# Head norms of a hybrid decoder layer: folded squares and 64x64 products in one block on TensorE

## Chip, cores and metric

One Trainium2 chip, all 8 cores; each core computes one batch element, and no data passes between them. The time is the device time of the slowest core in microseconds.

## What is computed

For each batch element x (4096 x 1024, float32), cut to what matters here:

```python
xn = rms_norm(x, ln_g)
b_gate, c_gate, x_conv, g_conv, x_lru, g_lru = split(xn @ w_in)      # six parts of 1024 columns
y_conv = b_gate * causal_conv3(c_gate * x_conv)                      # 8 heads of 128 channels
y_conv = headwise_rms_norm(y_conv, 8) * silu(g_conv)
u = causal_conv4(x_lru) + bias                                       # 16 heads of 64 channels
r, i = sigmoid(u @ w_a + b_a), sigmoid(u @ w_i + b_i)                # per head, 64 x 64
a = exp(8 * r * log_sigmoid(lam)); h = scan(a, sqrt(1 - a*a) * (i * u))
y_lru = headwise_rms_norm(h, 16) * silu(g_lru)
out = rms_norm(x + concat(y_conv, y_lru) @ w_out, final_g)
```

headwise_rms_norm divides each head's channels by the root of their mean square, at each position: over 128 channels for a conv head, over 64 for an LRU head.

## The kernel before

The sequence is cut into 4 stretches of 1024 positions, and the 1024 channels of each mixer into 8 groups of 128. A **unit** u = 0 to 31 is one stretch and one channel group (one conv head, two LRU heads); channels lie on the 128 partitions, positions along the row. A projection is one of the six kinds (X and GL: input and gate of the LRU; XC, CC, BB, GC: input, C, B and gate of the conv) for one half of 512 positions: 8 matmuls of 128x128 by 512 columns that add up in one PSUM bank (proj, L447). A unit has 12 of them, in the order of ORDER (L27; ORDER0 and ORDER1 for units 0 to 8). They use banks 0 to 3 in turn: projection q waits until the engine that reads the bank of projection q - 4 is done (L436 to L444).

Output blocks of 128 rows (out_half, L519 to L541) are two halves of 16 matmuls. Unit u = 9 to 40 computes block u - 9; units 32 to 40 have no projections. From unit 9 on, so, TensorE's work in a unit is 12 projections, 2 output halves, the norm products and the gate products.

**Norms.** The sum of squares over a head's channels is a product with a matrix of ones, which leaves the sum on all its partitions. norm_conv (L500, the matmul is on L503) multiplies cY2, the squares of y_conv in bf16, by a full 128x128 of ones, norm_lru (L505, L508) multiplies lUH, the squares of h, by blk, two 64x64 blocks of ones: one matmul of 512 columns each for the two halves of the positions. The squares are made on ScalarE by sq_y (L738, at the end of the unit) and sq_h (L744, in the next unit, after the scan), one operation of 128x1024 each. The norms of unit u - 1 are done in unit u. ScalarE then takes logarithm and exponential (ln_c, exp_c, ln_l, exp_l; L750 to L769), and VectorE multiplies by gate and gain (final_c L967, final_l L975).

**Gates.** gate (L479) multiplies lUH, which at this time holds u in bf16, by the head's 64x64 matrices. From unit 9 on (by_block) these are eight 64x64 matmuls per unit (L494), two for each of R and I and each half; half 1 reads rows that cast_u has put in exchanged order (L921), so that all four 64x64 quadrants of the array are used. gate waits for v_U (the cast of half 0) and for half 1 for v_UX (the two exchanged casts).

Small products and output halves share banks 4 to 7 in the order of the list aux; aux_free waits for the reader of the use four places before.

Each engine runs one queue in a written order, and all engines are coupled by semaphores. In a unit from 9 to 31:

- TensorE (pe_program): projections 0, 1, 2; output half 0; both conv norms; projection 3; output half 1; both LRU norms; projections 4, 5, 6; the gates; projections 7 to 11.
- VectorE (dve_program): add_out of half 0 (L1040), gate_c, two taps of the width-4 convolution (tap_u, L908), add_out of half 1, the third tap, gate_l (L1001), cast_u (L918, L921), final_c, final_l, stat_out, the next input row block (mk_xn), iu (L980), mul_c twice (L929), tap_c, final_out, two more tap_c, mul_b twice (L949), drive (L986), scan (L994).
- ScalarE (act_program): copies and taps of X out of PSUM (L673, L683), sq_h, ln_c, exp_c, ln_l, one copy of XC, exp_l, silu_l, the Square of an output row block with its sum (square_row, L652, into junk), silu_c, tanh_r, silu_l, two tanh_i, the second XC copy, a Square of an input block, tanh_r, silu_c, mult (three operations), decay, sq_y.
- GpSimd: halo columns, the powers of the row norms, and the weight DMAs. SyncE: DMAs of rows and transposes.

Of the kernel before, what the change touches and what calls it, by code (L numbers as in the profile page):

```python
# [41 lines left out]
def build_program(NM=4):  # L42
# [32 lines left out]
    xn = [sb("xn%d" % i, [128, D], BF16) for i in range(2)]  # L75
    junk = sb("junk", [128, D], BF16)
    st_i = [sb("sti%d" % i, [128, 4], F32) for i in range(8)]
# [31 lines left out]


    w_stage = dict(zip(FIRST, (l3, l4, l5[1], cSG[1], l2[1])))

# [4 lines left out]

    (a_X, a_U, a_XC, a_SL, a_SC, a_TR, a_TI, a_A, a_A2, a_Y2, a_LM, a_M, a_LC, a_RC, a_H2, a_LL, a_RL, a_SQ, a_par, a_g, a_LI, a_RI, a_XT) = (
        sem("a_" + k) for k in ("X", "U", "XC", "SL", "SC", "TR", "TI", "A", "A2", "Y2", "LM", "M", "LC", "RC", "H2", "LL",
                                "RL", "SQ", "par", "g", "LI", "RI", "XT"))  # L120

    a_last, v_last, a_end, v_end, d_end = (sem(k) for k in ("a_last", "v_last", "a_end", "v_end", "d_end"))

    (v_U, v_UX, v_CX, v_CV, v_Y, v_YM, v_NC, v_IU, v_DR, v_H, v_HM, v_NL, v_IS, v_XN, v_XT, v_O, v_OS, v_F, v_par, v_gw) = (
        sem("v_" + k) for k in ("U", "UX", "CX", "CV", "Y", "YM", "NC", "IU", "DR", "H", "HM", "NL", "IS", "XN", "XT", "O",
                                "OS", "F", "par", "gw"))

# [59 lines left out]
    def by_block(u):  # L187

        return u >= 9

    def order_of(u):
        return ORDER0 if u == 0 else ORDER1 if u <= 8 else ORDER
# [7 lines left out]
    for u in range(NU + 9):  # L200
        if out_of(u) is not None:
            aux.append(("O", 2 * out_of(u)))
        if 1 <= u <= NU:
            aux += [("NC", 2 * u - 2), ("NC", 2 * u - 1)]
        if out_of(u) is not None:
            aux.append(("O", 2 * out_of(u) + 1))
        if 1 <= u <= NU:
            aux += [("NL", 2 * u - 2), ("NL", 2 * u - 1)]
        if u < NU:
            aux += [("R", 2 * u), ("R", 2 * u + 1), ("I", 2 * u), ("I", 2 * u + 1)]  # L210
# [10 lines left out]
    for u in range(NU + 8):  # L221
        if out_of(u) is not None:
            squares.append(("out", out_of(u)))
        if u + 9 < NG:
            squares.append(("in", u + 9))
    sq_at = {use: n for n, use in enumerate(squares)}

    PW = lambda j, k: PAR[:, j, k:k + 1]
# [271 lines left out]
    def norm_conv(h, u, i):  # L500
        b = aux_free(h, "NC", 2 * u + i)
        h.wait_ge(a_Y2, u + 1)
        h.matmul(bank[b], lhsT=ones[:], rhs=cY2[:, half(i)], start=True, stop=True).then_inc(e_NC, 1)  # L503

    def norm_lru(h, u, i):  # L505
        b = aux_free(h, "NL", 2 * u + i)
        h.wait_ge(a_H2, u + 1)
        h.matmul(bank[b], lhsT=blk[:], rhs=lUH[:, half(i)], start=True, stop=True).then_inc(e_NL, 1)  # L508

# [33 lines left out]
    def pe_program(h):  # L543
# [10 lines left out]
        for u in range(NU + 9):  # L554
# [45 lines left out]
            if out_of(u) is not None and out_of(u) not in (NG - 8, NG - 7):  # L600
                out_half(h, out_of(u), 0)
            if u == 1:
                h.wait_ge(d_nrm, 32)
            if u == NU:
                out_half(h, NG - 8, 0, "early")
            if 1 <= u <= NU:
                norm_conv(h, u - 1, 0)
                norm_conv(h, u - 1, 1)
            if 1 <= u < NU:
                proj(h, u, 3)  # L610
            if out_of(u) is not None and out_of(u) not in (NG - 8, NG - 7):
                out_half(h, out_of(u), 1)
            if 1 <= u <= NU:
                norm_lru(h, u - 1, 0)
                norm_lru(h, u - 1, 1)
            if u < NU:
                proj(h, u, 4)
                proj(h, u, 5)
# [17 lines left out]
    def square_row(h, way, g):  # L636
# [3 lines left out]
        if way == "in":  # L640
            buf, s, v = xin_of(g)
            h.wait_ge(s, v)
            if g >= 8:
                h.wait_ge(v_XN, g - 7)
            acc = st_i[g % 8]
        else:
            buf = xr_of(g)[0][:]
            h.wait_ge(v_O, 2 * g + 2)
            if g >= 2:
                h.wait_ge(v_F, g - 1)  # L650
            acc = st_o[g % 2]
        h.activation(out=junk[:], in_=buf, func=AF.Square, accum_out=acc[:, 0:1]).then_inc(a_SQ, 1)  # L652

# [21 lines left out]
    def tap_x(h, u, i):  # L675
# [3 lines left out]
        if u >= 2 and i == 0:  # L679
            h.wait_ge(a_H2, u - 1)  # L680
            h.wait_ge(v_HM, u - 1)
            h.wait_ge(p_HS, u - 1)
# [3 lines left out]
    def copy_xc(h, u, i):  # L686
        h.wait_ge(e_proj["XC"], 2 * u + i + 1)
        if u >= 1 and i == 0:
            h.wait_ge(v_YM, u)
            h.wait_ge(a_Y2, u)  # L690
        h.activation(out=cB[:, half(i)], in_=pbank(u, "XC", i), func=AF.Copy).then_inc(a_XC, 1)
# [46 lines left out]
    def sq_y(h, u):  # L738
        h.wait_ge(v_Y, 2 * u + 2)
        if u >= 1:  # L740
            h.wait_ge(e_NC, 2 * u)
        h.activation(out=cY2[:], in_=cB[:], func=AF.Square).then_inc(a_Y2, 1)

    def sq_h(h, u):  # L744
        h.wait_ge(v_H, u + 1)
        h.wait_ge(e_I, 2 * u + 2)
        h.activation(out=lUH[:], in_=l2[u % 2][:], func=AF.Square).then_inc(a_H2, 1)

# [336 lines left out]
    def dve_program(h):  # L1085
# [26 lines left out]
        for u in range(NU + 9):  # L1112
# [22 lines left out]
            if u == 0:  # L1135
# [120 lines left out]
```

## Time and profile before

| | |
|---|---|
| time, median of 3 runs | 968.13 us (967.7 to 968.37) |
| profiled execution, slowest core (core 7), span | 968.1 us |
| spans of the eight cores in it | 965.2 to 968.1 us |
| TensorE busy | 947.6 us, 98% |
| VectorE busy | 773.1 us, 80% |
| ScalarE busy | 761.7 us, 79% |
| GpSimd busy | 146.0 us, 15% |

The profiled execution is recorded by its span from the first to the last instruction, and no time of its own stands beside that span; it agrees with the median of the runs to 0.03 us. In the profile, PE is TensorE's matmuls, PEld its weight loads, DVE VectorE, ACT ScalarE, POOL GpSimd. Ends of matmuls are modelled (each is shown longer than the distance to the next), so that the start of the next group says more than a duration.

### The profile page before, as it was taken

Reading aid. Unit: us, or ns where it says so; the run is one execution under the profiler, and the core shown is the slowest. Engines: PE = TensorE matmul, PEld = TensorE weight load, DVE = VectorE, ACT = ScalarE, POOL = GpSimd, SP = SyncE. Lnnn points to the kernel's source line nnn. Section 1 sums busy time; section 2 is a strip of 40 time slices with the busy share of each in tenths; the row PEclk is TensorE's granted clock in tenths of the full one; section 3 lists DMA queues with packets and bytes.
Section 4 is the critical chain, followed back from the end, with each engine's and each line's share of the span. In section 5 each row is a group of like instructions: output and inputs, shape, how many; then the busy total and the mean of one; then the engine's idle time right before and its main releaser. Section 6 shows DMA issues by size and latency. Waiting matters only on the chain.

```text
span 968.1 us, 16378 instructions; the slowest of 8 cores (965.2 to 968.1 us)
## 1 busy us (share of the span) xinstructions
PE 947.6 (98%) x4560; PEld 427.4 (44%) x4560; DVE 773.1 (80%) x825; ACT 761.7 (79%) x1053; POOL 146.0 (15%) x274
## 2 busy tenths in 40 slices
PE   5999999999999999999999999999999999999997
PEld 3444444444444444444444444444444444444443
DVE  4699999998888878888878888878877877877644
ACT  5699999998877778877778877778777778777522
POOL 1222222221111111121111111111000011000000
PEclk9999999999999999999999999999999999999999
DMA  8787676777445565445565445554234453330342
GB/s 264 157 153 146 126 134 134 132 151 150 94 108 115 109 142 132 100 108 119 111 142 124 102 112 115 115 120 97 72 84 88 109 109 83 73 86 22 110 174 109
DMA packets 47464, 114.48 MB, mean 118 GB/s; under 512 B 28177, under 2 KB 28305, under 8 KB 43538
## 3 DMA queue, kind: packets, MB, share of 16 engines
q0 software_dynamic: 6624, 53.48, 32.8%
q1 hardware_dynamic: 40322, 59.59, 19.8%
q8 instruction: 41, 0.67, 0.3%
q14 instruction: 45, 0.37, 0.1%
q10 hardware_dynamic: 432, 0.37, 0.1%
HBM read 143.83 MB, written 16.78 MB: 166 GB/s over the span
## 4 chain that ended last, share of the span: by engine, by line
PE 95%; DMA 1%; ACT 1%; issue 1%; DVE 0%; SPq 0%; POOL 0%; ACTq 0%; DVEq 0%; POOLq 0%
PE ps L447 67%; PE ps L539 23%; PE ps L508 1%; PE ps L503 1%; DMA Y<-x 1%; PE ps L494 1%; PE ps L497 1%; ACT junk L652 0%; SPq L249 0%; PE ps L460 0%; POOL sti L344 0%; DVE cB L943 0%; ACT l L736 0%; ACT sti L658 0%; DVE cB L949 0%
## 5 line engine op out<-in xcount | busy, mean ns | idle before, releaser
L447 PE MATMUL ps<-xnT,wbuf 128*128 128x512 bf16 x3056 | 677.9, 379 | 0.9 <-ACT l L683 0.5
L447 PEld LDWEIGHTS ps<-xnT,wbuf 128*128 128x128 bf16 x3056 | 296.9, 98 | 365.8 <-issue 12.7
L539 PE MATMUL ps<-wout,Y 128*128 128x512 bf16 x1024 | 229.0, 379 | 0.0
L539 PEld LDWEIGHTS ps<-wout,Y 128*128 128x128 bf16 x1024 | 100.2, 98 | 120.8
L908 DVE SCALAR_TENSOR_TENSOR l<-l,PAR,l 128x1024 f32<-128x1024 f32 x96 | 123.0, 1281 | 10.2 <-ACT l L683 3.7
L1040 DVE TENSOR_TENSOR xr<-ps,xr 128x512 f32<-128x512 f32 x56 | 38.5, 690 | 89.0 <-PE ps L539 89.0
L764 ACT ACTIVATE l<-ps,epsb 128x512 f32<-128x512 f32 x64 | 42.1, 696 | 73.0 <-PE ps L508 73.0
L349 POOL TENSOR_TENSOR sto<-sto,mhalf 128x1 f32<-128x1 f32 x31 | 30.5, 985 | 375.3 <-DVE sto L1012 375.3
L943 DVE SCALAR_TENSOR_TENSOR cB<-cA,PAR,cB 128x1024 f32<-128x1024 f32 x64 | 82.1, 1282 | 6.3 <-POOL cA L371 3.0
L994 DVE TENSOR_TENSOR_SCAN l<-l,HS 128x1024 f32<-128x1024 f32 x32 | 75.2, 2351 | 7.2 <-DVE l L986 7.2
L754 ACT ACTIVATE cA<-ps,epsb 128x512 f32<-128x512 f32 x64 | 40.5, 687 | 31.5 <-PE ps L503 31.5
L703 ACT ACTIVATE cSG<-ps 128x512 f32<-128x512 f32 x64 | 38.2, 596 | 28.5 <-PE ps L447 28.3
L980 DVE SCALAR_TENSOR_TENSOR l<-l,l 128x1024 f32<-128x1024 f32 x32 | 39.1, 1223 | 24.3 <-ACT l L718 24.3
L652 ACT ACTIVATE junk<-xin 128x1024 bf16<-128x1024 f32 x28 | 30.6, 1094 | 22.9 <-DVE xin L1040 22.9
L710 ACT ACTIVATE l<-ps,PAR 128x512 f32<-128x512 f32 x64 | 45.1, 706 | 2.0 <-PE ps L497 2.0
L683 ACT ACTIVATE l<-ps,PAR 128x512 f32<-128x512 f32 x64 | 46.3, 776 | 0.0
L344 POOL TENSOR_TENSOR sti<-sti,mhalf 128x1 f32<-128x1 f32 x24 | 28.7, 1198 | 115.1 <-DVE sti L1006 115.1
L986 DVE TENSOR_TENSOR l<-l 128x1024 f32<-128x1024 f32 x32 | 39.1, 1221 | 6.1 <-ACT l L730 5.0
L949 DVE TENSOR_TENSOR cB<-ps,cB 128x512 f32<-128x512 f32 x64 | 41.2, 685 | 3.2
L697 ACT ACT_TABLE_LOAD x32 | 41.1, 1283 | 3.4 <-PE ps L447 2.9
L929 DVE TENSOR_TENSOR cA<-ps,cB 128x512 f32<-128x512 f32 x64 | 41.7, 682 | 1.0 <-PE ps L447 0.9
L967 DVE SCALAR_TENSOR_TENSOR Y<-cSG,PAR,cA 128x1024 bf16<-128x1024 f32 x32 | 41.0, 1282 | 0.7
(95 smaller groups left out, 1044.8 us busy)
## 6 DMA issues: line engine op xcount, KB each, us to landing
wbuf<-w_in_r POOLq DMA_DIRECT2D x30, 1536.0 KB, 14.0
xin<-x SPq DMA_DIRECT2D x28, 512.0 KB, 4.2
xr<-x SPq DMA_DIRECT2D x28, 512.0 KB, 13.1
out<-xr SPq DMA_DIRECT2D x27, 512.0 KB, 3.0
Y<-x SPq DMA_DIRECT2D x8, 512.0 KB, 11.6
wout<-w_out_r POOLq DMA_DIRECT2D x8, 512.0 KB, 15.0
l<-w_in_r SPq DMA_DIRECT2D x4, 512.0 KB, 14.0
out<-xin SPq DMA_DIRECT2D x4, 512.0 KB, 2.7
```

The lines of the kernel that those rows point to most:

```text
L447: last = h.matmul(b, lhsT=wbuf[s][:, kk, k, :], rhs=xnT[m % 2][:, k, half(i)], start=(k == 0), stop=(k == NK - 1))
L539: last = h.matmul(bank[b], lhsT=y_block(m, t, c), rhs=wout[:, c, half(i)], start=(c == 0), stop=(c == 15))
L683: h.activation(out=l2[u % 2][:, half(i)], in_=pbank(u, "X", i), func=AF.Identity, scale=PW(j, P_LW + 3), bias=PW(j, P_LB)).then_inc(a_U, 1)
L697: h.activation(out=l5[u % 2][:, half(i)], in_=pbank(u, "GL", i), func=AF.Silu).then_inc(a_SL, 1)
L710: h.activation(out=l3[:, half(i)], in_=bank[abank("R", n)], func=AF.Tanh, scale=0.5, bias=PW(u % 8, P_BAH)).then_inc(a_TR, 1)
L764: h.activation(out=l4[:, half(i)], in_=bank[abank("NL", n)], func=AF.Ln, scale=1.0 / 64, bias=epsb[:]).then_inc(a_LL, 1)
L908: h.scalar_tensor_tensor(out=b[:], in0=l1[:, 3 - k:TS + 3 - k], scalar=PW(j, P_LW + 3 - k), in1=b[:], op0=ALU.mult, op1=ALU.add).then_inc( ...
L929: h.tensor_tensor(out=cA[:, 2 + i * H:2 + (i + 1) * H], in0=pbank(u, "CC", i), in1=cB[:, half(i)], op=ALU.mult).then_inc(v_CX, 1)
L943: h.scalar_tensor_tensor(out=cB[:], in0=cA[:, 2 - k:TS + 2 - k], scalar=PW(j, P_CW + 2 - k), in1=cB[:], op0=ALU.mult, op1=ALU.add).then_in ...
L949: h.tensor_tensor(out=cB[:, half(i)], in0=pbank(u, "BB", i), in1=cB[:, half(i)], op=ALU.mult).then_inc(v_Y, 1)
L967: h.scalar_tensor_tensor(out=y_of(m, 0, j), in0=tiles8(cSG[u % 2][:]), scalar=PW(j, P_CG), in1=tiles8(cA[:, 0:TS]), op0=ALU.mult, op1=ALU. ...
L994: h.tensor_tensor_scan(out=l2[u % 2][:], data0=l3[:], data1=l4[:], initial=HS[:, j:j + 1], op0=ALU.mult, op1=ALU.add).then_inc(v_H, 1)
```

## The change

From unit 8 on (quartered), in the numbering of the unit whose norms they are:

- sq_y makes four Squares of 64 rows by 512 columns instead of one of 128x1024. cS1 (in the memory of cY2, as float32) and cS2 (a new tile, in whose memory junk now lies) hold them so that rows 0 to 63 belong to half 0 and rows 64 to 127 to half 1, and channel c stands over channel c + 64.
- fold, a new operation, first in VectorE's unit, adds cS1 and cS2 into cFO (bf16, 128x512).
- norm_conv is two 64x64 products of 512 columns for each half, on cFO.
- sq_h makes three Squares, with half 1 in exchanged rows; norm_lru is two 64x64 products for each half.
- On TensorE both norms stand together, after projection 3 and before projection 4, and output half 1 comes after projection 4. The order of aux follows.
- Further waits: fold for the squares and the conv norms of the unit before, square_row for fold.

The diff without the lines that declare the semaphores a_YS, a_HX and v_FO:

```diff
@@ -73,7 +73,8 @@
     xin = [sb("xin%d" % i, [128, D], F32) for i in range(2)]
     xr = [sb("xr%d" % i, [128, D], F32) for i in range(2)]
     xn = [sb("xn%d" % i, [128, D], BF16) for i in range(2)]
-    junk = sb("junk", [128, D], BF16)
+    cS2 = sb("cS2", [128, H], F32)
+    cFO = sb("cFO", [128, H], BF16)
     st_i = [sb("sti%d" % i, [128, 4], F32) for i in range(8)]
     st_o = [sb("sto%d" % i, [128, 4], F32) for i in range(2)]
     mhalf = sb("mhalf", [128, 1], F32)
@@ -108,6 +109,9 @@
     x_first = [Y[:, g, :, :, :].rearrange("p a b t -> p (a b t)").bitcast(F32) for g in range(8)]
 
 
+    junk = cS2[:].bitcast(BF16)
+    cS1 = cY2[:].bitcast(F32)
+
     w_stage = dict(zip(FIRST, (l3, l4, l5[1], cSG[1], l2[1])))
 
     sem = lambda name: es.enter_context(nc.semaphore(name))
...
@@ -188,6 +192,10 @@
 
         return u >= 9
 
+    def quartered(v):
+
+        return v >= 8
+
     def order_of(u):
         return ORDER0 if u == 0 else ORDER1 if u <= 8 else ORDER
 
@@ -202,9 +210,11 @@
             aux.append(("O", 2 * out_of(u)))
         if 1 <= u <= NU:
             aux += [("NC", 2 * u - 2), ("NC", 2 * u - 1)]
+        if 1 <= u <= NU and quartered(u - 1):
+            aux += [("NL", 2 * u - 2), ("NL", 2 * u - 1)]
         if out_of(u) is not None:
             aux.append(("O", 2 * out_of(u) + 1))
-        if 1 <= u <= NU:
+        if 1 <= u <= NU and not quartered(u - 1):
             aux += [("NL", 2 * u - 2), ("NL", 2 * u - 1)]
         if u < NU:
             aux += [("R", 2 * u), ("R", 2 * u + 1), ("I", 2 * u), ("I", 2 * u + 1)]
@@ -224,6 +234,14 @@
         if u + 9 < NG:
             squares.append(("in", u + 9))
     sq_at = {use: n for n, use in enumerate(squares)}
+
+    def squares_in(v):
+
+        last = max(sq_at[("out", v - 9)] if v >= 9 else 0, sq_at[("in", v + 9)] if v + 9 < NG else 0)
+        return last + 1
+
+    def rows_of(two):
+        return slice(two * 64, (two + 1) * 64)
 
     PW = lambda j, k: PAR[:, j, k:k + 1]
     half = lambda i: slice(i * H, (i + 1) * H)
@@ -499,12 +517,30 @@
 
     def norm_conv(h, u, i):
         b = aux_free(h, "NC", 2 * u + i)
+        if quartered(u):
+            h.wait_ge(v_FO, u - 7)
+            last = None
+            for two in range(2):
+                last = h.matmul(bank[b][rows_of(two), :], lhsT=ones[rows_of(i), 0:64], rhs=cFO[rows_of(i), :],
+                                start=True, stop=True)
+            last.then_inc(e_NC, 1)
+            return
         h.wait_ge(a_Y2, u + 1)
         h.matmul(bank[b], lhsT=ones[:], rhs=cY2[:, half(i)], start=True, stop=True).then_inc(e_NC, 1)
 
     def norm_lru(h, u, i):
         b = aux_free(h, "NL", 2 * u + i)
         h.wait_ge(a_H2, u + 1)
+        if quartered(u):
+            if i == 1:
+                h.wait_ge(a_HX, 2 * (u - 7))
+            last = None
+            for two in range(2):
+                rows = rows_of(two ^ i)
+                last = h.matmul(bank[b][rows_of(two), :], lhsT=ones[rows, 0:64], rhs=lUH[rows, half(i)],
+                                start=True, stop=True)
+            last.then_inc(e_NL, 1)
+            return
         h.matmul(bank[b], lhsT=blk[:], rhs=lUH[:, half(i)], start=True, stop=True).then_inc(e_NL, 1)
 
     def transposes(h, g):
@@ -599,22 +635,22 @@
                         out_half(h, g, 1, part)
             if out_of(u) is not None and out_of(u) not in (NG - 8, NG - 7):
                 out_half(h, out_of(u), 0)
-            if u == 1:
-                h.wait_ge(d_nrm, 32)
             if u == NU:
                 out_half(h, NG - 8, 0, "early")
+            if 1 <= u < NU:
+                proj(h, u, 3)
             if 1 <= u <= NU:
                 norm_conv(h, u - 1, 0)
                 norm_conv(h, u - 1, 1)
+                norm_lru(h, u - 1, 0)
+                norm_lru(h, u - 1, 1)
             if 1 <= u < NU:
-                proj(h, u, 3)
+                proj(h, u, 4)
             if out_of(u) is not None and out_of(u) not in (NG - 8, NG - 7):
                 out_half(h, out_of(u), 1)
-            if 1 <= u <= NU:
-                norm_lru(h, u - 1, 0)
-                norm_lru(h, u - 1, 1)
             if u < NU:
-                proj(h, u, 4)
+                if u == 0:
+                    proj(h, u, 4)
                 proj(h, u, 5)
                 proj(h, u, 6)
                 if u == 0:
@@ -642,6 +678,8 @@
             h.wait_ge(s, v)
             if g >= 8:
                 h.wait_ge(v_XN, g - 7)
+            if g >= 18:
+                h.wait_ge(v_FO, g - 17)
             acc = st_i[g % 8]
         else:
             buf = xr_of(g)[0][:]
@@ -649,7 +687,8 @@
             if g >= 2:
                 h.wait_ge(v_F, g - 1)
             acc = st_o[g % 2]
-        h.activation(out=junk[:], in_=buf, func=AF.Square, accum_out=acc[:, 0:1]).then_inc(a_SQ, 1)
+            h.wait_ge(v_FO, min(g + 1, NU - 8))
+        h.activation(out=junk, in_=buf, func=AF.Square, accum_out=acc[:, 0:1]).then_inc(a_SQ, 1)
 
     def rstd_in(h, g):
 
@@ -678,6 +717,8 @@
         h.wait_ge(e_proj["X"], 2 * u + i + 1)
         if u >= 2 and i == 0:
             h.wait_ge(a_H2, u - 1)
+            if quartered(u - 2):
+                h.wait_ge(a_HX, 2 * (u - 9))
             h.wait_ge(v_HM, u - 1)
             h.wait_ge(p_HS, u - 1)
         h.activation(out=l2[u % 2][:, half(i)], in_=pbank(u, "X", i), func=AF.Identity, scale=PW(j, P_LW + 3),
@@ -687,7 +728,9 @@
         h.wait_ge(e_proj["XC"], 2 * u + i + 1)
         if u >= 1 and i == 0:
             h.wait_ge(v_YM, u)
-            h.wait_ge(a_Y2, u)
+            h.wait_ge(a_Y2, min(u, 8))
+            if quartered(u - 1):
+                h.wait_ge(a_YS, 4 * (u - 8))
         h.activation(out=cB[:, half(i)], in_=pbank(u, "XC", i), func=AF.Copy).then_inc(a_XC, 1)
 
     def silu_l(h, u, i):
@@ -737,6 +780,16 @@
 
     def sq_y(h, u):
         h.wait_ge(v_Y, 2 * u + 2)
+        if quartered(u):
+            h.wait_ge(e_NC, 16)
+            if u >= 9:
+                h.wait_ge(v_FO, u - 8)
+            for i in range(2):
+                h.activation(out=cS1[rows_of(i), :], in_=cB[rows_of(i), half(i)], func=AF.Square).then_inc(a_YS, 1)
+            h.wait_ge(a_SQ, squares_in(u))
+            for i in range(2):
+                h.activation(out=cS2[rows_of(i), :], in_=cB[rows_of(1 - i), half(i)], func=AF.Square).then_inc(a_YS, 1)
+            return
         if u >= 1:
             h.wait_ge(e_NC, 2 * u)
         h.activation(out=cY2[:], in_=cB[:], func=AF.Square).then_inc(a_Y2, 1)
@@ -744,6 +797,12 @@
     def sq_h(h, u):
         h.wait_ge(v_H, u + 1)
         h.wait_ge(e_I, 2 * u + 2)
+        if quartered(u):
+            h.activation(out=lUH[:, half(0)], in_=l2[u % 2][:, half(0)], func=AF.Square).then_inc(a_H2, 1)
+            for two in range(2):
+                h.activation(out=lUH[rows_of(1 - two), half(1)], in_=l2[u % 2][rows_of(two), half(1)],
+                             func=AF.Square).then_inc(a_HX, 1)
+            return
         h.activation(out=lUH[:], in_=l2[u % 2][:], func=AF.Square).then_inc(a_H2, 1)
 
     def ln_c(h, u, i):
@@ -948,6 +1007,12 @@
         h.wait_ge(v_CV, 3 * u + 3)
         h.tensor_tensor(out=cB[:, half(i)], in0=pbank(u, "BB", i), in1=cB[:, half(i)], op=ALU.mult).then_inc(v_Y, 1)
 
+    def fold(h, u):
+
+        h.wait_ge(a_YS, 4 * (u - 7))
+        h.wait_ge(e_NC, 2 * u)
+        h.tensor_tensor(out=cFO[:], in0=cS1, in1=cS2[:], op=ALU.add).then_inc(v_FO, 1)
+
     def gate_c(h, u):
         g = cSG[u % 2]
         h.wait_ge(v_Y, 2 * u + 2)
@@ -1153,6 +1218,8 @@
                 drive(h, u)
                 scan(h, u)
                 continue
+            if u <= NU:
+                fold(h, u - 1)
             if out_of(u) is not None:
                 add_out(h, out_of(u), 0)
             if 1 <= u <= NU:
```

## Rows read from the trace of the kernel before

**Rows 1.** Busy us of PE, PEld, DVE, ACT, POOL, then clock, DMA share, GB/s; one unit.

```profile
510.90:540.10 29.20, 29.20 (x141) 13.00 (x140) 24.06 (x27) 23.56 (x33) 4.64 (x8) 1.00 0.51 117
```

**Rows 2.** The page's chain that ended last, by engine.

```profile
PE 95%; DMA 1%; ACT 1%; issue 1%; DVE 0%; SPq 0%; POOL 0%; ACTq 0%; DVEq 0%; POOLq 0%
```

**Rows 3.** TensorE's timeline, one unit: start us, us, engine, line, what, count.

```profile
499.70 0.59 PE L503 MATMUL ps<-cY,ones 128*128 128x512 bf16 x2
500.13 1.89 PE L447 MATMUL ps<-xnT,wbuf 128*128 128x512 bf16 x8
501.86 3.62 PE L539 MATMUL ps<-wout,Y 128*128 128x512 bf16 x16
505.31 0.59 PE L508 MATMUL ps<-lUH,blk 128*128 128x512 bf16 x2
505.74 5.34 PE L447 MATMUL ps<-xnT,wbuf 128*128 128x512 bf16 x24
511.01 0.40 PE L494 MATMUL ps<-lUH,gw 64*64 64x512 bf16 x2
511.02 0.40 PE L494 MATMUL ps<-lUH,gwx 64*64 64x512 bf16 x2
...
511.57 13.99 PE L447 MATMUL ps<-xnT,wbuf 128*128 128x512 bf16 x64
```

**Rows 4.** Line 494, the gate products with gw, in the whole run.

```profile
L494 PE MATMUL ps<-lUH,gw x92: 376/388/400, 248.6 to 890.2; 64*64 64x512 bf16 x92
```

**Rows 5.** VectorE's timeline of the same unit; in brackets idle before and releaser.

```profile
500.04 0.69 DVE L1040 TENSOR_TENSOR xr<-ps,xr 128x512 f32<-128x512 f32 x1 [2.45 <-PE ps L539]
...
505.58 0.69 DVE L1040 TENSOR_TENSOR xr<-ps,xr 128x512 f32<-128x512 f32 x1 [1.14 <-PE ps L539]
506.19 1.28 DVE L908 SCALAR_TENSOR_TENSOR l<-l,PAR,l 128x1024 f32<-128x1024 f32 x1
507.38 1.22 DVE L1001 TENSOR_TENSOR l<-l 128x1024 f32<-128x1024 f32 x1
508.52 0.42 DVE L918 CAST lUH<-l 128x512 bf16<-128x512 f32 x1
508.97 0.88 DVE L921 CAST lUH<-l 64x512 bf16<-64x512 f32 x2
...
514.25 1.23 DVE L980 SCALAR_TENSOR_TENSOR l<-l,l 128x1024 f32<-128x1024 f32 x1 [0.64 <-ACT l L718]
515.39 1.28 DVE L929 TENSOR_TENSOR cA<-ps,cB 128x512 f32<-128x512 f32 x2
...
524.38 2.35 DVE L994 TENSOR_TENSOR_SCAN l<-l,HS 128x1024 f32<-128x1024 f32 x1 [0.24 <-DVE l L986]
```

**Rows 6.** VectorE's timeline in the start-up.

```profile
20.67 1.28 DVE L1027 SCALAR_TENSOR_TENSOR xn<-Y,sti,lng 128x1024 bf16<-128x1024 f32 x1 [1.21 <-ACT sti L661]
```

**Rows 7.** TensorE's timeline in the start-up.

```profile
22.09 0.61 PE L515 MATMUL ps<-idb,xn 128*128 128x128 bf16 x8 [1.89 <-DVE xn L1027]
```

**Rows 8.** ScalarE's timeline of the same unit.

```profile
500.23 1.27 ACT L754 ACTIVATE cA<-ps,epsb 128x512 f32<-128x512 f32 x2 [1.14 <-PE ps L503]
...
523.70 1.04 ACT L742 ACTIVATE cY<-cB 128x1024 bf16<-128x1024 f32 x1
524.65 1.06 ACT L673 ACTIVATE l<-ps 128x512 f32<-128x512 f32 x2
...
526.93 1.06 ACT L747 ACTIVATE lUH<-l 128x1024 bf16<-128x1024 f32 x1
```

**Rows 9.** Busy time in stretches of the start-up; the clock stands behind POOL.

```profile
28.00:30.00 2.00, 1.92 (x17) 1.84 (x18) 0.20 (x1) 1.59 (x3) 1.70 (x4) 0.50 1.05 287
30.00:32.00 2.00, 2.00 (x7) 0.75 (x6) 1.89 (x3) 0.00 (x0) 0.00 (x0) 0.69 1.07 157
```

**Rows 10.** TensorE's timeline after the last projection.

```profile
905.67 0.59 PE L503 MATMUL ps<-cY,ones 128*128 128x512 bf16 x2
```

**Rows 11.** VectorE's timeline there.

```profile
903.28 2.35 DVE L994 TENSOR_TENSOR_SCAN l<-l,HS 128x1024 f32<-128x1024 f32 x1 [0.24 <-DVE l L986]
```

More of the change, by code:

```diff
@@ L116, in build_program @@
     e_R, e_I, e_NC, e_NL, e_T, e_O, e_g = (sem("e_" + k) for k in ("R", "I", "NC", "NL", "T", "O", "g"))
-    (a_X, a_U, a_XC, a_SL, a_SC, a_TR, a_TI, a_A, a_A2, a_Y2, a_LM, a_M, a_LC, a_RC, a_H2, a_LL, a_RL, a_SQ, a_par, a_g, a_LI, a_RI, a_XT) = (
+    (a_X, a_U, a_XC, a_SL, a_SC, a_TR, a_TI, a_A, a_A2, a_Y2, a_LM, a_M, a_LC, a_RC, a_H2, a_LL, a_RL, a_SQ, a_par, a_g, a_LI, a_RI, a_XT, a_YS, a_HX) = (
         sem("a_" + k) for k in ("X", "U", "XC", "SL", "SC", "TR", "TI", "A", "A2", "Y2", "LM", "M", "LC", "RC", "H2", "LL",
-                                "RL", "SQ", "par", "g", "LI", "RI", "XT"))
+                                "RL", "SQ", "par", "g", "LI", "RI", "XT", "YS", "HX"))
     a_last, v_last, a_end, v_end, d_end = (sem(k) for k in ("a_last", "v_last", "a_end", "v_end", "d_end"))
-    (v_U, v_UX, v_CX, v_CV, v_Y, v_YM, v_NC, v_IU, v_DR, v_H, v_HM, v_NL, v_IS, v_XN, v_XT, v_O, v_OS, v_F, v_par, v_gw) = (
+    (v_U, v_UX, v_CX, v_CV, v_Y, v_YM, v_NC, v_IU, v_DR, v_H, v_HM, v_NL, v_IS, v_XN, v_XT, v_O, v_OS, v_F, v_par, v_gw, v_FO) = (
         sem("v_" + k) for k in ("U", "UX", "CX", "CV", "Y", "YM", "NC", "IU", "DR", "H", "HM", "NL", "IS", "XN", "XT", "O",
-                                "OS", "F", "par", "gw"))
+                                "OS", "F", "par", "gw", "FO"))
     (p_one, p_ini, p_gw, p_HX, p_HL, p_HA, p_HC, p_HS, p_PI, p_PO) = (
```

## Prediction

> **What bounds the kernel now.** I read the busy time of one steady unit first (units 9 to 31 each hold twelve projections and the two halves of one output block). In its 29.20 us TensorE is busy for all of it at full granted clock, VectorE for 24.06 and ScalarE for 23.56 [rows 1]. The chain that ended last is TensorE for 95% [rows 2]. So a change gains what it takes from TensorE's stream and loses what it makes TensorE wait; work on the other engines costs nothing until TensorE stands before its result.
>
> Next, TensorE's timeline of one unit [rows 3]. The second output half, sixteen 512-column products, runs from 501.86 to 505.31: 0.2156 us each. Two conv norm products take 499.70 to 500.13, two LRU ones 505.31 to 505.74: 0.43 each, 0.86 a unit. The eight 64x64 gate products are the model for the new block. The 24 products from 505.74 should end at 505.74 + 24 x 0.2156 = 510.91; the gates start at 511.01 and the next projection at 511.57, so a gate block costs 0.66: two waves of four (0.43) and 0.1 at either edge. There are 23 such blocks (92 products with gw, four a unit), the first at 248.6, the last at 890.2 [rows 4]: 641.6 / 22 = 29.16 us a unit.
>
> Last, VectorE's timeline [rows 5], for what the reader must see is an order: add of the first output half, gate_c, two taps, add of the **second** half, third tap, gate_l, the casts into lUH that the gates multiply, then the rest. It stood idle 2.45 us before the first add and 1.14 before the second, both times for TensorE.
>
> **The change part by part.**
>
> *The norms on TensorE.* Four full products (0.86) go, one block of eight 64x64 ones comes. Bounds: 0.43 (two waves, no edges) and eight one after another, 8 x 0.216 + 0.2 = 1.93. I take the gate block's 0.66, since all four quadrants are used twice there too: a gain of 0.20 a unit. In [rows 3] the four products of the first gate wave start at 511.01 and 511.02, and two of them write the two halves of one bank from different row groups. The Trainium skill, TensorEngine Tiling (Array Packing), "Gotcha 1: PSUM Pressure", says different row tiles cannot access one PSUM bank at the same time. By that rule the LRU pairs would serialize; by the rows they do not, and I go by the rows, keeping it as a rival.
>
> *The order on TensorE.* It was: out half 0, conv norms, projection 3, out half 1, LRU norms, projections 4, 5, 6, gates. It becomes: out half 0, projection 3, norm block, projection 4, out half 1, projections 5, 6, gates. Between the end of out half 1 and the gates lay the LRU norms and 24 products, 511.01 - 505.31 = 5.70 us. Now 16 products and the edge lie there: 3.45 + 0.10 = 3.55.
>
> What must happen in this time on VectorE is not moved. From the end of out half 1 (505.31): its add starts 0.27 later at 505.58, tap at 506.19, gate_l at 507.38, casts at 508.52 and 508.97, the last over at 508.97 + 0.88 = 509.85 [rows 5]. That is 4.54. From a VectorE end to the matmul it releases: xn written from 20.67 to 21.95 [rows 6], transposes at 22.09 [rows 7], so 0.14. The exchanged gate products (gate, i = 1, waits v_UX) can start 4.68 after out half 1. Before, that left 5.70 - 4.68 = 1.02 of slack. Now TensorE is there after 3.55 and stands **1.13 us in every unit**. The first gate product can go ahead (its own cast is over 0.9 earlier), but the other six and all that follows are behind the wait. VectorE cannot catch up from one unit to the next: it waits for out half 1 itself, with idle time before the add growing to about 3 us.
>
> Net per unit: +1.13 - 0.20 = +0.93; counted as a loop, 4.68 + gates from that point (0.56) + 112 products (24.15) + norm block 0.66 = 30.05 against 29.16, +0.89. I take **+0.91**, 23 times: **+20.9**. Bounds: the release may cost 0 to 0.3, the block 0.43 to 1.93; apart from full serialization +0.6 to +1.3 a unit.
>
> *ScalarE.* sq_y goes from one 128x1024 Square (523.70 to the next start at 524.65 [rows 8]) to four of 512 columns on 64 rows; not in the trace, nearest are pairs of 128x512 copies, 0.95 from start to the next group [rows 8], so 0.48 each, at least 0.25 if cost went with rows and at most 0.6: +1.0. sq_h goes from one to three: +0.5. It is covered: sq_h ended at 526.93 + 1.06 = 527.99, ScalarE then waited for the conv norms, as it did 1.14 before 500.23 [rows 8], and these now come a projection (1.73) later. Its wait for the LRU norms goes, so after the block it runs ahead of before. Projection 4's bank was copied long ago. Nothing reaches TensorE.
>
> *fold, first on VectorE in each unit.* A 128x512 f32 add, like the 0.69 of the output add [rows 5]; bounds 0.4 to 0.8. The scan starts at 524.38 and takes 2.35; the squares end at 523.70 + 1.9 = 525.6, before the scan is over. It takes 0.7 of the 2.45 idle before the unit's first add. Without that cover it would come once a unit on TensorE, +16.
>
> *Banks.* The norm block's fourth bank needs the add of out half 0: 0.27 + 0.69 + 0.14 = 1.10 after that half, against 1.73 of projection 3. Out half 1 needs ln_c's first half, which ends some 0.7 after 500.23 where the norms began at 499.70: 1.4 with the release, against 0.66 + 1.73. The closest is projection 10, which takes CC's bank: VectorE's casts to iu took 514.25 - 509.85 - 0.64 idle = 3.76, then 1.14 to mul_c at 515.39, 0.7 to its end, 0.14 to TensorE: 5.74 after the casts, 5.60 after the delayed gates. TensorE comes there 0.56 + 24 x 0.2156 = 5.73 after them. Slack 0.1: costed at nothing, up to 0.3 in the range. DMAs and SyncE's and GpSimd's queues keep their order; transfers have a longer unit. junk and cS1/cS2 share memory, but the waits on v_FO and a_SQ are met a few us early.
>
> *Unit 32*, the end of the norms. The slot of its conv norms is 905.67 [rows 10], in the times of the kernel before. The scan runs 903.28 to 905.63 [rows 11]; fold only then, to 906.2, so the conv products start at 906.36. sq_h can start at 905.77, its third part ends at about 907.3, so the last two 64x64 products start at 907.46 and the next product at 907.77. Before: 905.67 + 0.86 = 906.53. **+1.2** (0.5 to 2.5). The rest of the tail is output products with the last norms needed some 9 us later.
>
> **Sum** against the profiled span 968.1 (the median of the runs, 968.13, is the same number within 0.03, so nothing is added around it): 968.1 + 20.9 + 1.2 = **990.2 us**.
>
> **Rivals.**
> *Gates not delayed (faster).* If the path from out half 1 to the exchanged casts were 3.55 us or less instead of 4.68, the stall would vanish and 0.20 x 23 be gained, less 1.2 in unit 32: 968.1 - 4.6 + 1.2 = 964.7. The place is the wait on v_UX. For it: VectorE is idle 5 us a unit, and only 82% busy. Against: this idle time lies ahead of the second add, and all five operations after it have their rows. At about 3.70 it would be a tie. I give 6% to faster, 2% to the tie at about 968.
>
> *Small products serialize.* The mechanism is that products of different row groups wait for each other on a bank: two more waves in the LRU half, +0.43 x 24 = +10: 1000.5. All eight in series: +1.27 x 24 = +30: 1021. The norm block's order (row group 0 twice, then 1 twice) differs from the gates', which is for it; the gates' 0.66 is against. 6%. By the page's rule named above the time would be the 1000.5.
>
> *The granted clock falls.* TensorE now stands once a unit. In the start-up, after waits such as the 1.89 of [rows 7] with short work between, the clock was 0.50 (the 1.2 GHz level) from 28 to 30 us and 0.69 in the mean of the next two [rows 9]: 1.0 + 0.6 = 1.6 us lost. Once in each of 23 units that is +37: 1027. Against: here a single gap of 1.1 stands in 30 us of dense products. 5%.
>
> *The change does not do what it says*: the diff switches all norms from unit 8 on; I see no way.
>
> **How the numbers follow.** Forecast 81%: 990.2, own range 984 to 998 from the bounds of release, bank slack and unit 32. Serialization 6%, clock 5%, faster 6%, tie 2%. The 8-in-10 range takes the forecast's range, and reaches to the milder serialization above and a smaller stall below: 982 to 1001. A change under 0.2% (2 us) can't be told from none here. Faster 0.06, same 0.02, slower 0.92.
>
> **What would show it.** In the profile after: a unit of about 30.05 us; a wait of VectorE-released gates on TensorE, about 1.1 us a unit behind the 64-row casts; VectorE's idle time before the second output add risen from 1.14 to about 3 us, and before the first add fallen; a norm block of about 0.66 with ScalarE's 3.1 us wait for the LRU norms gone; full granted clock. The forecast is wrong if gates follow projection 6 without a gap, if the norm block takes over 1 us, or if the gap stands elsewhere, such as before projection 10.

## The result

The changed kernel takes 1003.03 us (median of 4 runs, 1002.67 to 1004.05), the kernel before 968.25 us in the same session; the ratio is 1.0354 (95% interval 1.0342 to 1.0366). Here and below, executions in which one die of the chip ran at a lower granted clock and took longer are left out. The forecast was slower, 990.2 us with a range of 982 to 1001: the direction and the place were right, and the size was 13 us short, 2 us outside the range.

One stretch of 31 us of the changed kernel, columns as in [rows 1], and its chain by engine, as in [rows 2]:

```profile
600.00:631.00 31.00, 30.30 (x148) 13.25 (x147) 25.06 (x28) 26.40 (x39) 4.91 (x8) 1.00 0.53 115
```

```profile
PE 83%; DVE 6%; issue 6%; ACT 1%; DMA 1%; DVEq 1%; SPq 0%; POOL 0%; ACTq 0%; POOLq 0%
```

TensorE, which had been busy for all of its time, stands 0.7 us in 31 even by modelled ends, at full granted clock; the chain lies 12 points less on TensorE, and VectorE and issue have 6% each. ScalarE is busy for 26.4 of the 31 us and VectorE for 25.1; neither is a bound.

TensorE's timeline of one unit, to be read against [rows 3]:

```profile
542.18 1.89 PE L465 MATMUL ps<-xnT,wbuf 128*128 128x512 bf16 x8
544.00 0.41 PE L524 MATMUL ps<-cFO,ones 64*64 64x512 bf16 x4
544.25 0.39 PE L540 MATMUL ps<-lUH,ones 64*64 64x512 bf16 x4
544.56 1.90 PE L465 MATMUL ps<-xnT,wbuf 128*128 128x512 bf16 x8
546.30 3.62 PE L575 MATMUL ps<-wout,Y 128*128 128x512 bf16 x16
549.75 3.62 PE L465 MATMUL ps<-xnT,wbuf 128*128 128x512 bf16 x16
553.53 0.40 PE L512 MATMUL ps<-lUH,gw 64*64 64x512 bf16 x2 [0.16 <-DVE lUH L977]
554.43 0.40 PE L512 MATMUL ps<-lUH,gwx 64*64 64x512 bf16 x2 [0.50 <-DVE lUH L980]
554.66 0.40 PE L512 MATMUL ps<-lUH,gw 64*64 64x512 bf16 x2
555.26 0.40 PE L512 MATMUL ps<-lUH,gwx 64*64 64x512 bf16 x2 [0.19 <-issue]
555.60 13.99 PE L465 MATMUL ps<-xnT,wbuf 128*128 128x512 bf16 x64
```

The norm block fills the slot from 543.91 (542.18 + 8 x 0.2156) to 544.56: 0.65. Output half 1 ends at 549.75. The first exchanged gate pair starts at 554.43, **4.68 us later, the forecast to the digit**; its slot was at 553.30. What was not forecast comes behind it: the last pair starts 0.60 after the pair before it, where one wave is 0.23, and from the exchanged pair to the next projection it is 1.17 where [rows 3] have 0.55.

VectorE's timeline there, against [rows 5]:

```profile
540.09 0.67 DVE L1014 TENSOR_TENSOR cFO<-cY,cS 128x512 bf16<-128x512 f32 x1
...
550.02 0.69 DVE L1105 TENSOR_TENSOR xr<-ps,xr 128x512 f32<-128x512 f32 x1 [3.10 <-PE ps L575]
...
552.96 0.42 DVE L977 CAST lUH<-l 128x512 bf16<-128x512 f32 x1
553.41 0.88 DVE L980 CAST lUH<-l 64x512 bf16<-64x512 f32 x2
```

The idle time before the second output add grew from 1.14 to 3.10 us, and the add starts 0.27 after output half 1, the casts end at 553.41 + 0.88 = 554.29. VectorE waits for TensorE and then TensorE for VectorE, in each unit. fold takes 0.67 in time that was idle. The waits of TensorE's gate line, from the table of waits (us in total, times, longest):

```profile
PEld ps L512 <- issue: 40.2, 70, 0.8
...
PE ps L512 <- DVE lUH L980: 11.6, 23, 0.5
```

The modelled matmul ends make the second row look small: 0.5 us a unit where the slot was missed by 1.13. And the weight loads of the gates behind the wait:

```profile
554.40 0.14 PEld L512 LDWEIGHTS ps<-lUH,gwx 64*64 64x64 bf16 x2 [0.77 <-issue]
554.63 0.14 PEld L512 LDWEIGHTS ps<-lUH,gw 64*64 64x64 bf16 x2
555.23 0.14 PEld L512 LDWEIGHTS ps<-lUH,gwx 64*64 64x64 bf16 x2 [0.46 <-issue]
```

They come one pair at a time, at 554.40, 554.63 and 555.23. In the kernel before, the loads of all four gate pairs start within 0.04 us, and the same row of the table of waits is a quarter as large:

```profile
511.01 0.11 PEld L494 LDWEIGHTS ps<-lUH,gw 64*64 64x64 bf16 x2 [0.42 <-issue]
...
511.05 0.11 PEld L494 LDWEIGHTS ps<-lUH,gwx 64*64 64x64 bf16 x2
...
PEld ps L494 <- issue: 9.7, 23, 0.4
```

From the third gate pair of unit 9 (248.66) to that of unit 31 (921.50) there are 672.8 / 22 = 30.58 us a unit, against 29.15 from the same pairs before. The 1.17 of this unit is the largest; over the run it is 1.01 to 1.17, with a mean of 1.06.

ScalarE, against [rows 8]:

```profile
537.04 1.27 ACT L788 ACTIVATE cY<-cB 64x512 f32<-64x512 f32 x2
538.33 1.28 ACT L791 ACTIVATE cS<-cB 64x512 f32<-64x512 f32 x2
...
541.92 0.65 ACT L801 ACTIVATE lUH<-l 128x512 bf16<-128x512 f32 x1
542.59 1.28 ACT L803 ACTIVATE lUH<-l 64x512 bf16<-64x512 f32 x2
544.57 1.26 ACT L813 ACTIVATE cA<-ps,epsb 128x512 f32<-128x512 f32 x2 [0.69 <-PE ps L524]
```

The four Squares of sq_y take 2.6 us, where 0.95 was, the three of sq_h 1.95 where 1.06 was: 0.64 for each of 64 rows by 512 columns, more than the 0.48 of the 128-row copies from which the forecast took it, and hardly less than the one Square of 128 rows by 512 (L801, 0.67 from start to start). It is hidden, as forecast: ScalarE still stands 0.69 us before the conv norms.

The end of the norms, against [rows 10]:

```profile
930.97 6.64 PE L575 MATMUL ps<-wout,Y 128*128 128x512 bf16 x30
938.12 0.65 PE L524 MATMUL ps<-cFO,ones 64*64 64x512 bf16 x4 [0.52 <-DVE cFO L1014]
...
939.62 0.40 PE L540 MATMUL ps<-lUH,ones 64*64 64x512 bf16 x2 [0.62 <-ACT lUH L803]
940.34 55.84 PE L575 MATMUL ps<-wout,Y 128*128 128x512 bf16 x258 [0.31 <-ACT cA L813]
```

From the first output product to the start of half 1 it is 940.34 - 930.97 = 9.37 us; before it was 30 x 0.2156 + 0.86 = 7.33. Unit 32 costs 2.0 us more.

### The profile page after: what moved, and what is told of

Same layout as the page of the kernel before. It is cut to its first block, busy times and chain, and to the rows that moved or that the text cites. A ratio compares the mean times of both kernels' runs of the same rounds, so it can differ in the third digit from the quotient of the medians.

```text
span 1001.9 us, 16923 instructions; the slowest of 8 cores (1000.6 to 1001.9 us)
## 1 busy us (share of the span) xinstructions
PE 964.8 (96%) x4656; PEld 429.6 (43%) x4656; DVE 787.2 (79%) x849; ACT 821.0 (82%) x1173; POOL 152.9 (15%) x274
## 4 chain that ended last, share of the span: by engine, by line
PE 83%; DVE 6%; issue 6%; ACT 1%; DMA 1%; DVEq 1%; SPq 0%; POOL 0%; ACTq 0%; POOLq 0%
PE ps L465 57%; PE ps L575 21%; DVE l L967 3%; PE ps L512 2%; DVE lUH L980 1%; DMA Y<-x 1%; PE ps L524 1%; PE ps L515 1%; PE ps L540 0%; ACT cS L691 0%; DVE cB L1002 0%; PE ps L544 0%; DVE lUH L977 0%; PE ps L529 0%; SPq L267 0%
## 5 line engine op out<-in xcount | busy, mean ns | idle before, releaser
L761 ACT ACTIVATE l<-ps,PAR 128x512 f32<-128x512 f32 x64 | 40.5, 686 | 38.0 <-DVE Y L1040 38.0
L753 ACT ACTIVATE l<-ps,PAR 128x512 f32<-128x512 f32 x64 | 44.2, 692 | 26.8 <-PE ps L512 24.7
L691 ACT ACTIVATE cS<-xin 128x1024 bf16<-128x1024 f32 x28 | 30.1, 1077 | 24.0 <-DVE xin L1105 24.0
L400 POOL COPY HS<-l 128x1 f32<-128x1 f32 x32 | 19.7, 616 | 176.8 <-DVE l L1059 176.8
L724 ACT ACTIVATE l<-ps,PAR 128x512 f32<-128x512 f32 x64 | 46.5, 783 | 0.0
L988 DVE TENSOR_TENSOR cA<-ps,cB 128x512 f32<-128x512 f32 x64 | 41.8, 683 | 1.0 <-PE ps L465 0.9
```

Source lines behind the costliest of these rows:

```text
L724: h.activation(out=l2[u % 2][:, half(i)], in_=pbank(u, "X", i), func=AF.Identity, scale=PW(j, P_LW + 3), bias=PW(j, P_LB)).then_inc(a_U, 1)
L753: h.activation(out=l3[:, half(i)], in_=bank[abank("R", n)], func=AF.Tanh, scale=0.5, bias=PW(u % 8, P_BAH)).then_inc(a_TR, 1)
L761: h.activation(out=l4[:, half(i)], in_=bank[abank("I", n)], func=AF.Tanh, scale=0.5, bias=PW(u % 8, P_BIH)).then_inc(a_TI, 1)
L988: h.tensor_tensor(out=cA[:, 2 + i * H:2 + (i + 1) * H], in0=pbank(u, "CC", i), in1=cB[:, half(i)], op=ALU.mult).then_inc(v_CX, 1)
```

## The experiments

All run beside the kernel before, with the ratio to it and its 95% interval. Two theories stand against each other. **Order**: the new place of output half 1 puts TensorE before casts that cannot be earlier. **Form**: the 64x64 products, fold and ScalarE's extra Squares cost what was lost. A second pair is on the 0.5 us that the forecast missed: **issue** (what stands behind a wait that held TensorE's queue is sent out one by one, and each further wait costs) against **array** (waves of small products out of step).

### e1_add_behind_casts: the wait taken away on VectorE

```diff
-            if out_of(u) is not None:
+            if out_of(u) is not None and u >= NU:
                 add_out(h, out_of(u), 1)
...
             if u < NU:
                 cast_u(h, u)
+                add_out(h, out_of(u), 1)
```

> The changed kernel, but VectorE adds the second output half behind the casts of lUH instead of ahead of the third tap (units 9 to 31). If the order is the cause (TensorE's gates wait for casts that stand behind an add that waits for an output half which now ends one projection later), the 1.1 us wait of the gates goes, and with it the late gate products behind it: 28.96 us a unit (29.16 less 0.20 of the norm block), in all 968.1 - 4.6 + 2.0 (unit 32 as measured) = 965.5 us. If the 64x64 products, the folding or ScalarE's extra 1.8 us a unit are the cause, it stays above 990.

Measured: 966.74 us, ratio 0.9976 (0.9966 to 0.9986). TensorE's and VectorE's timelines:

```profile
532.90 3.62 PE L465 MATMUL ps<-xnT,wbuf 128*128 128x512 bf16 x16
536.45 0.40 PE L512 MATMUL ps<-lUH,gw 64*64 64x512 bf16 x2
536.46 0.40 PE L512 MATMUL ps<-lUH,gwx 64*64 64x512 bf16 x2
536.69 0.38 PE L512 MATMUL ps<-lUH,gw 64*64 64x512 bf16 x2
...
537.01 13.99 PE L465 MATMUL ps<-xnT,wbuf 128*128 128x512 bf16 x64
```

```profile
532.98 0.87 DVE L980 CAST lUH<-l 64x512 bf16<-64x512 f32 x2
533.88 0.69 DVE L1105 TENSOR_TENSOR xr<-ps,xr 128x512 f32<-128x512 f32 x1
```

The casts now end at 532.98 + 0.87 = 533.85, ahead of the gates' slot; both gate pairs start together at 536.45, the whole block takes the 0.56 of before, and from unit 9 to 31 it is 28.95 us a unit. One operation moved within one engine's queue gives back some 36 us. The change as it was made, with all its small products and its ScalarE work, is faster than the kernel before once the casts don't stand behind the add. That is the order theory's result, and the late gate products went with the wait. The gain on the kernel before is small, 0.24%, but its interval lies below 1.

### e3_order_alone: full products in the new order

The edit is to the kernel before:

```diff
+            if 1 <= u < NU:
+                proj(h, u, 3)
             if 1 <= u <= NU:
                 norm_conv(h, u - 1, 0)
                 norm_conv(h, u - 1, 1)
+                norm_lru(h, u - 1, 0)
+                norm_lru(h, u - 1, 1)
             if 1 <= u < NU:
-                proj(h, u, 3)
+                proj(h, u, 4)
             if out_of(u) is not None and out_of(u) not in (NG - 8, NG - 7):
                 out_half(h, out_of(u), 1)
-            if 1 <= u <= NU:
-                norm_lru(h, u - 1, 0)
-                norm_lru(h, u - 1, 1)
             if u < NU:
-                proj(h, u, 4)
+                if u == 0:
+                    proj(h, u, 4)
```

The list aux follows this order from unit 9 on.

> The kernel before with full products, only in the new order on TensorE, with the banks in that order. Order theory: the wait of 1.13 and the late gate products (0.6) stay, and nothing is gained: 4.68 + 1.17 + 24.15 + 0.86 = 30.86 us a unit, 968.1 + 23 x 1.70 + 0.9 in unit 32 = 1008 us, slower than the changed kernel. If form or extra work is the cause: 968 to 970 us.

Measured: 1006.66 us, ratio 1.0387 (1.0367 to 1.0408). TensorE's gates:

```profile
526.31 0.40 PE L496 MATMUL ps<-lUH,gwx 64*64 64x512 bf16 x2 [0.51 <-DVE lUH L925]
526.55 0.40 PE L496 MATMUL ps<-lUH,gw 64*64 64x512 bf16 x2
526.99 0.40 PE L496 MATMUL ps<-lUH,gwx 64*64 64x512 bf16 x2
527.33 13.99 PE L449 MATMUL ps<-xnT,wbuf 128*128 128x512 bf16 x63
```

The pattern is the changed kernel's: the last pair 0.44 behind the one before, 1.02 from the exchanged pair to the projection. With no small norm product at all the order alone costs more than the change does: 30.77 us a unit against 30.58.

### e2_small_products_old_order: small products in the old order

The edit undoes the change's diff of pe_program and of aux and keeps the rest:

```diff
-            if 1 <= u < NU:
-                proj(h, u, 3)
             if 1 <= u <= NU:
                 norm_conv(h, u - 1, 0)
                 norm_conv(h, u - 1, 1)
+            if 1 <= u < NU:
+                proj(h, u, 3)
+            if out_of(u) is not None and out_of(u) not in (NG - 8, NG - 7):
+                out_half(h, out_of(u), 1)
+            if 1 <= u <= NU:
                 norm_lru(h, u - 1, 0)
                 norm_lru(h, u - 1, 1)
-            if 1 <= u < NU:
+            if u < NU:
                 proj(h, u, 4)
-            if out_of(u) is not None and out_of(u) not in (NG - 8, NG - 7):
-                out_half(h, out_of(u), 1)
-            if u < NU:
-                if u == 0:
-                    proj(h, u, 4)
```

> The changed kernel with fold and 64x64 products, but in the order of before on TensorE (conv norms ahead of projection 3, LRU norms behind output half 1). Order theory: each group of four 64x64 products costs one wave and two edges, 0.22 + 0.2 = 0.42, as much as the two full products it replaces, the gates do not wait, unit 32 costs 0.6 more: 968 to 969 us. If form or extra work is the cause: 990 to 1003 us.

Measured: 969.96 us, ratio 1.0013 (1.0001 to 1.0024). TensorE's timeline around the conv norms:

```profile
525.89 3.62 PE L573 MATMUL ps<-wout,Y 128*128 128x512 bf16 x16
529.44 0.41 PE L522 MATMUL ps<-cFO,ones 64*64 64x512 bf16 x4
529.78 1.90 PE L463 MATMUL ps<-xnT,wbuf 128*128 128x512 bf16 x8
```

Output half 0 ends at 525.89 + 3.45 = 529.34, four small products later it is 529.78: 0.44, where the two full ones took 0.43. The single wave saves 0.22 and its two edges take it back. A unit takes 29.18 us against 29.15, and unit 32, from its first output product to the one behind the LRU norms, 11.63 against 10.79. So the form costs 1.5 us in all, and it gains only when one block holds eight products, as in the new order. The Trainium skill, TensorEngine Tiling (Array Packing), section "Key Properties", says that a change of tiling mode drains TensorE; the 0.1 at either edge (the first small product starts at 529.44 for a slot at 529.34) agrees.

### e5_full_products_add_behind: what the small products are worth

e3_order_alone with VectorE's edit of e1_add_behind_casts, no other:

```diff
-            if out_of(u) is not None:
+            if out_of(u) is not None and u >= NU:
                 add_out(h, out_of(u), 1)
...
             if u < NU:
                 cast_u(h, u)
+                add_out(h, out_of(u), 1)
```

> The new order on TensorE and VectorE's add of the second output half behind the casts, with the full products of before (no fold, no 64x64 norms). What differs from e1_add_behind_casts is then the small products alone. If they give what the gate block suggested, 0.20 us a unit less 1.1 in unit 32, this lies at 29.16 us a unit and 968.1 + 0.9 = 969.0 us, some 2 to 3 us above e1_add_behind_casts. If the small products give nothing and the gain there came from the order, it lies at e1's 966.7.

Measured: 970.36 us, ratio 1.0012 (1.0002 to 1.0022), against 0.9976 for e1_add_behind_casts. A unit takes 29.15 us against 28.95 there. The small products are worth about 0.36% or 3.5 us in all, as 23 x 0.20 - 1.0 = 3.6 says; the 1.0 is unit 32, which takes 9.37 us up to its second output half in one and 8.36 in the other.

### e4_gate_waits_once and e7_four_more_waits: the price of a wait behind the wait

Every gate product's helper waits again for what the one before it has waited for. One kernel takes four such repeated waits away from the pairs behind the exchanged one (and one ahead of it), the other adds four to the last pair:

```diff
# e4_gate_waits_once
-        h.wait_ge(v_U, 4 * u + 4)
+        if not by_block(u) or (gi, i) == (0, 0):
+            h.wait_ge(v_U, 4 * u + 4)
         if by_block(u):
-            if i == 1:
+            if i == 1 and gi == 0:
                 h.wait_ge(v_gw, 4)
                 h.wait_ge(v_UX, 2 * (u - 8))
# e7_four_more_waits
             if i == 1:
                 h.wait_ge(v_gw, 4)
                 h.wait_ge(v_UX, 2 * (u - 8))
+                if gi == 1:
+                    for _ in range(2):
+                        h.wait_ge(v_gw, 4)
+                        h.wait_ge(v_UX, 2 * (u - 8))
```

> The changed kernel, in which the gates wait for v_U, v_gw and v_UX only once, ahead of the first product that needs each (the later products of the same queue come behind it anyway). If the last gate pair is late (0.5 to 0.6 us behind the pair before it, where 0.23 is one wave) because waits and products have still to be issued one by one after the queue stood, this takes away four of the six waits behind the first exchanged pair: some 0.3 us a unit, 995 to 997 us. If the array itself is the cause (waves of 64x64 products out of step after the first product went ahead), it stays at 1003 us.

> The changed kernel with four more waits, all long met, ahead of the last gate pair. The issue theory: each wait behind the point where the queue stood costs about 0.10 us (four fewer gave 30.64 - 30.25 = 0.39 us a unit), so 31.04 us a unit and 1012 us. If the last pair is late for another reason and e4_gate_waits_once gained by chance of phase: 1003 us, or less than 3 us more.

Measured: e4_gate_waits_once 996.67 us, ratio 1.0282 (1.0264 to 1.0301); e7_four_more_waits 1016.0 us, ratio 1.0496 (1.0472 to 1.052). The gates of e4_gate_waits_once, then those of e7_four_more_waits:

```profile
249.75 0.40 PE L513 MATMUL ps<-lUH,gwx 64*64 64x512 bf16 x2 [0.50 <-DVE lUH L981]
249.88 0.40 PE L513 MATMUL ps<-lUH,gw 64*64 64x512 bf16 x2
250.00 0.40 PE L513 MATMUL ps<-lUH,gwx 64*64 64x512 bf16 x2
250.34 1.90 PE L465 MATMUL ps<-xnT,wbuf 128*128 128x512 bf16 x8
```

```profile
530.37 0.40 PE L516 MATMUL ps<-lUH,gwx 64*64 64x512 bf16 x2 [0.50 <-DVE lUH L984]
530.61 0.40 PE L516 MATMUL ps<-lUH,gw 64*64 64x512 bf16 x2
531.51 0.40 PE L516 MATMUL ps<-lUH,gwx 64*64 64x512 bf16 x2 [0.50 <-issue]
```

Starts behind the pair before, by the number of waits ahead of the pair (one of them is always that on the bank): one wait 0.12 to 0.13 in most units and 0.21 to 0.28 in six, two 0.23 in most, four 0.44 to 0.60 (changed kernel), eight 0.86 to 1.02. That is about 0.11 us each. The time of a unit goes with it, by -0.38 and +0.48 us (30.20 and 31.06). e7_four_more_waits lies 4 us above the 1012 expected though its unit is as expected; 1.9 us of that arose before unit 9's gates, which its profiled core reached at 249.42 and that of the changed kernel at 247.52.

Neighbouring pairs use different quadrants of the array and can overlap; two exchanged pairs use the same ones and are 0.24 apart in the kernel before. With one wait each they come to 0.25, so the array would have let the changed kernel's last pair start at 554.68 and not at 555.26. In e1_add_behind_casts, where the queue does not stand, the same waits cost nothing. Both directions fit the issue theory, and the array theory explains neither.

### e8_half1_behind_norms: undoing projection 4's place

```diff
-            if 1 <= u < NU:
-                proj(h, u, 4)
             if out_of(u) is not None and out_of(u) not in (NG - 8, NG - 7):
                 out_half(h, out_of(u), 1)
+            if 1 <= u < NU:
+                proj(h, u, 4)
```

> The changed kernel with output half 1 straight behind the norm block and projection 4 behind it. The gates then have 24 products ahead of them as before (5.3 us against 4.68 needed), so the wait on the casts goes; but half 1 takes the bank of the first conv norm, which ScalarE has read about 1.4 us after the block begins, against 0.66: a wait of 0.7 us a unit there, and 0.1 to 0.3 of issue behind it. 29.16 - 0.20 + 0.75 to 1.05 = 29.7 to 30.0 us a unit, 982 to 990 us. If the bank is free in time: 966 us, and projection 4 was moved for nothing.

Measured: 986.09 us, ratio 1.0176 (1.0161 to 1.019). TensorE's norm block and what follows it:

```profile
535.90 0.41 PE L524 MATMUL ps<-cFO,ones 64*64 64x512 bf16 x4
...
537.29 3.61 PE L575 MATMUL ps<-wout,Y 128*128 128x512 bf16 x16 [0.77 <-ACT cA L813]
```

Half 1 starts 1.39 after the block begins (1.4 in the prediction's bank sum), 0.83 behind its slot at 536.46, and the gates no longer wait. A unit takes 29.79 us, 0.8 more than in e1_add_behind_casts. Projection 4 ahead of half 1 covers this wait on a bank, and opens a longer one on the casts.

### e6_last_unit_as_before: the end mended as well

This is e1_add_behind_casts in which unit 31's norms are full products in the old order, with the counts of the waits to match:

```diff
     def quartered(v):
-        return v >= 8
+        return 8 <= v < NU - 1
...
                 norm_conv(h, u - 1, 1)
+            if 1 <= u < NU:
                 norm_lru(h, u - 1, 0)
                 norm_lru(h, u - 1, 1)
-            if 1 <= u < NU:
                 proj(h, u, 4)
             if out_of(u) is not None and out_of(u) not in (NG - 8, NG - 7):
                 out_half(h, out_of(u), 1)
+            if u == NU:
+                norm_lru(h, u - 1, 0)
+                norm_lru(h, u - 1, 1)
...
```

> e1_add_behind_casts with the norms of the last unit (31, on TensorE in unit 32) in the full form and old order. Unit 32 took 9.37 us from its first output product to its second half where the kernel before took 7.33: the difference of 2.0 should go, 966.7 - 2.0 = 964.7 us, faster than both kernels. If the 2.0 was hidden in the tail anyway: 966.7.

Measured: 964.68 us, ratio 0.9952 (0.9939 to 0.9965): faster than both kernels and than e1_add_behind_casts. TensorE's first output product after the projections and the long row of the tail:

```profile
894.76 6.64 PE L575 MATMUL ps<-wout,Y 128*128 128x512 bf16 x30
...
905.55 52.40 PE L575 MATMUL ps<-wout,Y 128*128 128x512 bf16 x237
```

In between lie 46 output products and four norm products: 905.55 - 894.76 = 10.79 = 46 x 0.2156 + 0.86. The 2.0 us are gone.

## Why the prediction was right in direction and wrong in size

- *That order on VectorE decides, 4.68 us from output half 1 to the exchanged gates*: right. The trace has 4.68, e1_add_behind_casts takes it away by order alone, e3_order_alone makes it by order alone.
- *The norm block, 0.66 as the gates*: right (0.65). The rule that the prediction took from the Trainium skill, TensorEngine Tiling (Array Packing), "Gotcha 1: PSUM Pressure", would have made it longer. Here the four LRU products, two to a bank from different row groups, take from 544.25 to 544.56, so for two row groups that write different halves of a bank's partitions this trace does not bear the rule out. The order of row groups didn't matter.
- *0.56 from the exchanged pair to the next projection*: **this step failed.** It was read from a block before which TensorE's queue had not stood. Behind the wait it took 1.17 in the unit shown and, over the run, 30.58 - 29.15 = 1.43 us a unit was added instead of 0.91: 0.52 x 23 = 12.0 us. Of the 0.52, 0.50 lies in this step (1.06 on the mean against 0.56). The prediction counted the waits on semaphores that were long met as free. e4_gate_waits_once and e7_four_more_waits show about 0.11 us each, and between the exchanged pair and the end of the gates there are six. The measured 1.43 lies outside the 0.6 to 1.3 that the prediction gave for a unit.
- *Unit 32, 1.2 us*: mis-sized, 2.0 measured, inside its bounds. The Squares of 64 rows take 0.64 and not 0.48 each, and half 1 then also waited 0.31 for ln_c's bank, as ln_c stands behind them on ScalarE.
- *ScalarE, +1.5 us a unit, hidden*: +2.5, hidden. *Projection 10, slack 0.1*: no wait on mul_c's bank (L988) stands among TensorE's waits.
- *29.16 us a unit before*: read from the first gw pair of unit 9 to the second one of unit 31 [rows 4], which is 0.01 too much (29.15), without effect on the sum.
- *Sum*: 12.0 + 0.8 = 12.8 more than forecast; the profiled core began the output blocks 1.2 us earlier than that of before (232.72 against 233.88), which leaves, to 0.1, the 11.7 between 990.2 and the span of 1001.9.
- *The range* took 0 to 0.3 us for the release of the gates, a bound from one matmul after one wait; a queue of four pairs needed a bound of its own.
- *Rivals*: the granted clock stayed full (1.00 in the stretch above), the small products did not serialize, and the gates were delayed.

Open stays a rest of 0.1 us a unit in e4_gate_waits_once (30.20 against 30.07 of the forecast). Most of its units take 30.14; in six the last gate pair comes 0.08 to 0.15 later, and two are 0.3 longer elsewhere. Which waits do this was not tried. Also not tried was one block for norms and gates together.

## What to carry to other kernels

When work moves within one engine's queue, write down for each reader of what is moved how long its own queue needs from there to what the first engine needs next; here 3.55 us of products faced 4.68 us of VectorE work that nobody had touched. The cure can be in the other queue: an operation that waits for late data should stand behind those that others are waiting for. And a wait that is always met is free only while its queue runs ahead; right behind a wait that holds, each one counts, so take out the repeated ones there.

## What was not expected of the hardware

- A met semaphore wait costs TensorE's queue about 0.11 us when the queue has just stood, and nothing visible when it hasn't. In the kernel before the four pairs of gate weight loads start at 511.01 to 511.05; behind the wait the last three pairs start at 554.40 to 555.23. The Trainium skill, TensorE: Matmul & The Clock Gate, section "Step-by-step: what each phase is for", says that weight loads are pulled ahead of running matmuls where the row groups don't conflict or the background buffer is loaded. The kernel before agrees, as the second wave's loads (511.04) stand ahead of its products (511.25); behind the wait each load stands only 0.03 ahead of its products.
- ScalarE's Square of 64 rows by 512 columns took 0.64 us start to start and one of 128 rows by 512 took 0.67, while a copy of 128 rows by 512 took about 0.48. Fewer rows saved nothing to speak of, and the copy was no measure for the Square.
- Four 64x64 products between full ones cost as much as two full ones (0.44 and 0.43), eight cost 0.65.
